# Block ends of a gated FFN: ScalarE's order of squaring and rounding, the place of two weight transfers, and VectorE's order of a low half and some scales

## The chip, the cores and the metric

One NeuronCore of one Trainium2 chip runs the whole program. The metric is the device time of one execution in microseconds (us). The engines are TensorE (PE in the rows; PEld is its weight load), VectorE (DVE), ScalarE (ACT) and GpSimd (POOL). SyncE (SP) issues most DMA transfers; ScalarE issues some from its own queue (ACTq in the rows).

## The reference, cut to what matters

Two layers of a transformer block with two token streams (512 latent, 256 context tokens) and a conditioning vector:

```python
def swiglu(h, w_gate, w_up, w_down):
    return (jax.nn.silu(h @ w_gate) * (h @ w_up)) @ w_down
...
    sh_a, sc_a, ga_a, sh_f, sc_f, ga_f = jnp.split((silu_c @ w_mod + b_mod)[:, None, :], 6, axis=-1)
...
    x = x + ga_a * (o @ w_out)
    x = x + ga_f * swiglu(modulate(rms_norm(x, g_ffn), sh_f, sc_f), w_gate, w_up, w_down)
```

All is float32, `w_gate` and `w_up` are 1024 x 2816, `w_down` is 2816 x 1024, `w_mod` 1024 x 6144. The change touches the FFN alone (`swiglu`), and the part of `silu_c @ w_mod` that is computed during the FFN of layer 0.

## The kernel before, in words

**The FFN.** The hidden width is 22 tiles `f` of 128 features, in three chunks of 8, 8 and 6 (`CHUNKS`). For each tile of a chunk TensorE computes a gate unit into `acc[0]` and an up unit into `acc[1]` (`gate_up`); after the last tile of a chunk follows its down stage, eight down units `j` of 128 output features each (`dense` over the chunk's tiles, a step `k` per tile), which are added to the residual `x_t`. Layer 0 works on all 768 tokens, layer 1 only on the 512 latent ones. Every product is three float16 matmuls: weights and activations are split into a high and a low half, after scaling by powers of two.

**What the other engines do for a tile f.** ScalarE: squares of the gate and up weights two tiles ahead (`square_pair(f + 2)`), Silu of the gate unit, the high half of the product (`hidden[:, 0]`, semaphore `hid_hi`), then the high halves of the weights two tiles ahead (`round_pair(f + 2)`). VectorE: `prod` (silu times up), a chain of six small scale operations for the weights two tiles ahead (`scale_weights(f + 2)`, lines 1968 to 1979), then the low half of the product (`hidden[:, 1]`, L2062, semaphore `hid_lo`), which needs `hid_hi`. GpSimd makes the low halves of the weights (`split_pair`, L797 and L800).

**What they do for a down unit j.** SP loads its weights (`load_down`, three buffers, a load waits for the split of the unit three before). ScalarE squares them (`square_down(j)`, L1548); TensorE sums the squares over partitions by one small matmul (`sum_down`, L981); VectorE makes a scale of the sum and multiplies the weights by it (`scale_down(j)`, L2000 to L2012); ScalarE rounds them to the high half (`round_down(j)`, L1557) while GpSimd makes the low ones (`split_down(j)`, L814 and L816, semaphore `down_ready`). TensorE waits for `down_ready` at the head of each unit. The first three units are prepared during the last three tiles of the chunk. From then on TensorE's program has the sum for unit j + 2 inside unit j, ahead of step 3:

```python
                            if k == 3 and 1 <= j < KT - 2:
                                sum_down(r + 2)
```

so in unit 1, ahead of step 3, TensorE waits until ScalarE has squared unit 3. Step 0 of unit 0 needs the low half of the last tile but one, and its last step that of the last tile (`hidden_tile`).

**The late modulation (layer 0 only).** Twenty pieces of `silu_c @ w_mod` are computed by VectorE during the FFN of layer 0. The weights come in chunks of 1 MB (`late_chunk`), issued from ScalarE's queue ahead of and behind the Silu of a tile; pieces 0 to 11 have one chunk, pieces 12 to 19 two. There are two buffers, so an issue waits (`mod_half`) until VectorE has worked through the chunk that lay there before, and what is queued behind the issue on ScalarE waits with it. VectorE works through a piece after the tile's product (`late_modulation`, L2092 and L2094, 16 operations). The pieces of tiles 7 and 15 (numbers 7 and 14), the last tiles of chunks 0 and 1, VectorE does in the down stage, after residual 6; their chunks are issued at tiles 7 and 15 like the others.

**Order.** Each engine's program is written out in order by hand, with counting semaphores between them; nothing is reordered at run time.

Of the kernel before, what the change touches and what calls it, by code (L numbers as in the profile page):

```python
# [34 lines left out]
DEPTH = 2  # L35
GRID_W, ROWS = 64, 8
HD = 64
FT = 22
CHUNKS = [8, 8, 6]
# [17 lines left out]
N_LATE_GATE = KT // 2  # L57
LATE_AT = [f for f in range(FT) if f not in (12, 21)]
LATE_IN_DOWN = {0: 7, 1: 15}
LATE_STEPS = [KT * 2] * len(LATE)  # L60
UNITS_PER_LAYER = 16 + KT + sum(2 * n + KT for n in CHUNKS)

# [144 lines left out]
def trunk(nc, x, c, ctx, c_ctx, w_mod, b_mod, norm_attn, norm_ffn, w_in, qk_norm, sink, rpb, w_out,  # L207
# [4 lines left out]
    with ExitStack() as stack:  # L212
# [201 lines left out]
        def u_pair(l, f, s):  # L414
            ch = sum(f >= sum(CHUNKS[:c + 1]) for c in range(len(CHUNKS)))
            return u_gate(l, ch) + 2 * (f - sum(CHUNKS[:ch])) + s

        ring = []
        for ll in range(DEPTH):
            ring += [(u_in(ll) + j, 2) for j in range(16)]  # L420
            ring += [(u_mod(n), 1) for n in range(len(ATTN_MOD) if ll == 0 else 0)]
            ring += [(u_out(ll) + j, 6) for j in range(KT)]
        ring_of = {u: r for r, (u, _) in enumerate(ring)}

        def n_down(l, ch, j):

            return (l * len(CHUNKS) + ch) * KT + j

        def u_of_down(r):

            return u_down(r // (len(CHUNKS) * KT), r // KT % len(CHUNKS)) + r % KT

        def landed(u):

            r = ring_of[u]
            return 16 * sum(loads for _, loads in ring[r % 2:r + 1:2])
# [399 lines left out]
        def _(pe):  # L836
# [146 lines left out]
            for l in range(DEPTH):  # L983
# [232 lines left out]
                for ch, n in enumerate(CHUNKS):  # L1216
                    f0 = sum(CHUNKS[:ch])
                    pe.wait_ge(resid, 32 * l + KT * (ch + 1) - 1)
                    def late_modulation(i):

                        pe.wait_ge(mod_step, sum(LATE_STEPS[:i + 1]))
                        _, _, tiles, streams = LATE[i]
# [79 lines left out]
        def _(sc):  # L1302
# [55 lines left out]
            for l in range(DEPTH):  # L1358
# [162 lines left out]
                def square_pair(f):  # L1521

                    loads = sum(home(p) == home(f) for p in range(f + 1)) + l * sum(home(p) == home(f) for p in range(FT))
                    for s in range(2):
                        sc.wait_ge(pair_in[home(f)], 32 * loads)
                        if l or f or s:
                            sc.wait_ge(weight_sq, 2 * (l * FT + f) + s)
                        sc.activation(squares_out[:, :], pair_raw[home(f)][:, s, :, :].rearrange("p k n -> p (k n)"), ACT.Square,  # L1528
                                      accum_out=weight_sum[:, 2 * f + s:2 * f + s + 1]).then_inc(weight_sq, 1)
# [12 lines left out]
                def square_down(ch, j, l=l):  # L1542

                    r, n = n_down(l, ch, j), CHUNKS[ch]
                    sc.wait_ge(down_in[r % 3], 16 * (r // 3 + 1))
                    if r:
                        sc.wait_ge(down_sq, r)
                    sc.activation(squares_down[:, 0:n * P], down_raw[r % 3][:, 0:n, :].rearrange("p k n -> p (k n)"), ACT.Square,  # L1548
                                  accum_out=down_sum[:, r % 4:r % 4 + 1]).then_inc(down_sq, 1)

                def round_down(ch, j, l=l):

                    r, n = n_down(l, ch, j), CHUNKS[ch]
                    sc.wait_ge(down_scaled, r + 1)
                    if r >= 4:
                        sc.wait_ge(unit_done, u_of_down(r - 4) + 1)
                    sc.activation(down_w[r % 4][:, 0, 0:n, :], down_raw[r % 3][:, 0:n, :], ACT.Copy).then_inc(down_hi, 1)  # L1557
# [32 lines left out]
                for ch, n in enumerate(CHUNKS):  # L1590
                    f0 = sum(CHUNKS[:ch])
                    for f in range(f0, f0 + n):
                        if f >= f0 + n - 3:
                            square_down(ch, f - (f0 + n - 3))
                        if f + 2 < FT:
                            square_pair(f + 2)
                        if l == 0 and f in LATE_AT:
                            late_chunk(LATE_AT.index(f), 0)
                        sc.wait_ge(unit_done, u_pair(l, f, 0) + 1)
                        sc.activation(silu_g[:, 0:w], acc[0][:, 0:w], ACT.Silu, scale=weight_scale[:, 2, 2 * f:2 * f + 1]  # L1600
                                      ).then_inc(silu_done, 1)
                        if f >= f0 + n - 2:
                            round_down(ch, f - (f0 + n - 2))
                        if l == 0 and f in LATE_AT:
                            late_chunk(LATE_AT.index(f), 1)
                        sc.wait_ge(prod_done, l * FT + f + 1)
                        sc.activation(hidden[:, 0, f - f0, 0:w], prod[:, 0:w], ACT.Copy, scale=2.0 ** -11).then_inc(hid_hi, 1)  # L1607
                        if f == f0 + n - 1:
                            round_down(ch, 2)
                        if f + 2 < FT:  # L1610
                            round_pair(f + 2)
                    if ch < len(CHUNKS) - 1 or l == DEPTH - 1:
                        square_down(ch, 3)
                        for j in range(3, KT):
                            if j + 1 < KT:
                                square_down(ch, j + 1)
                            round_down(ch, j)

            for t in range(0, 4, 2):
                sc.wait_ge(y_ps, t + 1)  # L1620
# [4 lines left out]
        def _(ve):  # L1625
# [129 lines left out]
            for l in range(DEPTH):  # L1755
# [208 lines left out]
                def scale_weights(f):  # L1964

                    n, cols = l * FT + f, slice(2 * f, 2 * f + 2)
                    ve.wait_ge(weight_ps, n + 1)
                    ve.tensor_scalar(weight_bits[:, :].bitcast(I32), mod_ps[:, 0:2].bitcast(I32), 24, 23, ALU.logical_shift_right,
                                     ALU.logical_shift_left).then_inc(scale_bits, 1)
                    ve.wait_ge(scale_bits, n + 1)  # L1970
                    ve.tensor_scalar(weight_scale[:, 0, cols], weight_bits[:, :], 2.0 ** 50, 2.0 ** -63, ALU.mult, ALU.max
                                     ).then_inc(scale_back, 1)
                    ve.wait_ge(scale_back, n + 1)
                    ve.tensor_scalar(weight_scale[:, 2, cols], weight_scale[:, 0, cols], act_scale[:, l, 1:2], None, ALU.mult)
                    ve.reciprocal(weight_scale[:, 1, cols], weight_scale[:, 0, cols]).then_inc(weight_scaled, 1)  # L1975
                    ve.wait_ge(weight_scaled, n + 1)
                    ve.tensor_scalar(prod_scale[:, f:f + 1], weight_scale[:, 1, 2 * f:2 * f + 1], act_scale[:, l, 2:3], 2.0 ** -32,
                                     ALU.mult, ALU.mult)
                    ve.scalar_tensor_tensor(out=hid_scale[:, f:f + 1], in0=weight_scale[:, 2, 2 * f:2 * f + 1], scalar=2.0 ** 43,
                                            in1=weight_scale[:, 2, 2 * f + 1:2 * f + 2], op0=ALU.mult, op1=ALU.mult  # L1980
                                            ).then_inc(hid_scaled, 1)
# [67 lines left out]
                for ch, n in enumerate(CHUNKS):  # L2049
                    f0 = sum(CHUNKS[:ch])  # L2050
                    def product(f):
                        n = l * FT + f
                        if n:
                            ve.wait_ge(hid_lo, n)
                        ve.wait_ge(unit_done, u_pair(l, f, 1) + 1)
                        ve.wait_ge(silu_done, n + 1)
                        ve.scalar_tensor_tensor(out=prod[:, 0:w], in0=acc[1][:, 0:w], scalar=prod_scale[:, f:f + 1],  # L2057
                                                in1=silu_g[:, 0:w], op0=ALU.mult, op1=ALU.mult).then_inc(prod_done, 1)
                        if f + 2 < FT:
                            scale_weights(f + 2)  # L2060
                        ve.wait_ge(hid_hi, n + 1)
                        ve.scalar_tensor_tensor(out=hidden[:, 1, f - f0, 0:w], in0=hidden[:, 0, f - f0, 0:w], scalar=-2.0 ** 11,  # L2062
                                                in1=prod[:, 0:w], op0=ALU.mult, op1=ALU.add).then_inc(hid_lo, 1)

                    def add_late(i):

# [7 lines left out]
                    def late_modulation(i):  # L2074
# [4 lines left out]
                        for h, (which, half) in enumerate(LATE_HALVES):  # L2079
# [3 lines left out]
                            for k in range(KT):  # L2083
                                for b in range(streams):
                                    step = sum(LATE_STEPS[:i]) + KT * half + streams * k + b
                                    if k:
# [12 lines left out]
                    for f in range(f0, f0 + n):  # L2099
# [5 lines left out]
                        if l == 0 and f - 2 in LATE_AT:  # L2105
                            add_late(LATE_AT.index(f - 2))
                        if l == 0 and f in LATE_AT and f not in LATE_IN_DOWN.values():
                            late_modulation(LATE_AT.index(f))
# [18 lines left out]
                    for j in range(KT):  # L2127
# [4 lines left out]
                        if l == 0 and j == 6:  # L2132
                            late_modulation(LATE_AT.index(LATE_IN_DOWN[ch]))

# [53 lines left out]
```

## Time and profile before

| | |
|---|---|
| median of 3 runs | 1769.37 us (1766.54 to 1769.83) |
| profiled execution, its time | 1770.69 us |
| its span, first to last instruction | 1768.9 us |
| TensorE busy | 1655.5 us, 94% of the span |
| VectorE, ScalarE, GpSimd busy | 60%, 43%, 44% |
| mean granted TensorE clock | 0.98 of full speed |

Times inside the profile count from the start of the span. A busy TensorE is one that has matmuls under way; the granted clock says at which speed: 1.00 is 2.4 GHz and 0.50 is 1.2 GHz, and a value between is a mean over the stretch.

### The profile page before, as it was taken

The page shows a single profiled execution, that of the slowest core. Times are in us where ns is not written, and L with a number is a line of the kernel's source. Part 1 is how long each engine was busy: PE and PEld are TensorE (multiplying, and loading weights), DVE is VectorE, ACT ScalarE, POOL GpSimd, SP SyncE. Part 2 cuts the span into 40 slices and gives each one's busy share as a digit, 9 for nine tenths or more (in the row PEclk, how much of TensorE's full clock was granted, in tenths as well). Part 3 has the DMA queues.
Part 4 walks back from the last instruction along what each step waited for, and adds up shares of the span by engine and source line. Part 5 has one row for each costly group of instructions (what it writes and reads, how often), then busy time and mean ns, then how long its engine had stood idle before and what let it go on. Part 6 is the DMA issues. An engine that isn't in the chain of part 4 may idle for free.

```text
span 1768.9 us, 28583 instructions
## 1 busy us (share of the span) xinstructions
PE 1655.5 (94%) x11013; PEld 1123.6 (64%) x11013; DVE 1062.5 (60%) x2071; ACT 755.3 (43%) x1362; POOL 781.4 (44%) x576
## 2 busy tenths in 40 slices
PE   7999989978989999999999989997988899999998
PEld 3688878867856656665566657886876543443444
DVE  4534499895468973668448754458995515315334
ACT  3222378874143341343323223226874455255242
POOL 2244345653523443344333343442335467466463
PEclk9999999999989999999999999999999999999999
DMA  9345453313135522344326222553003242243222
GB/s 322 46 120 141 125 134 93 91 49 87 33 95 156 154 61 84 96 153 133 96 72 217 78 63 57 141 132 99 11 2 105 62 131 84 72 131 91 64 84 84
DMA packets 317285, 179.17 MB, mean 101 GB/s; under 512 B 88526, under 2 KB 310494, under 8 KB 317150
## 3 DMA queue, kind: packets, MB, share of 16 engines
q1 hardware_dynamic: 284542, 143.63, 29.6%
q10 hardware_dynamic: 32608, 33.71, 5.9%
q8 instruction: 88, 1.44, 0.3%
q14 instruction: 47, 0.39, 0.1%
HBM read 158.97 MB, written 2.83 MB: 91 GB/s over the span
## 4 chain that ended last, share of the span: by engine, by line
PE 48%; DVE 15%; issue 4%; ACT 3%; DMA 1%; SPq 1%; ACTq 0%; POOL 0%; DVEq 0%
PE acc L940 44%; DVE mod_acc L2094 5%; DVE stat L1888 1%; DVE prob_t L1902 1%; DVE mod_acc L2092 1%; DVE act L1726 1%; DVE scaled_ffn L1740 1%; DVE prod L2057 1%; DVE hidden L2062 1%; PE side L1129 1%; DMA mod_chunk<-in_w_mod 1%; ACT prob_t L1490 0%; ACT pair_w L1539 0%; DVE o_sum L1914 0%; PE small L1228 0%
## 5 line engine op out<-in xcount | busy, mean ns | idle before, releaser
L940 PE MATMUL acc<-act,pair_w 128*128 128x512 f16 x3168 | 580.8, 345 | 7.4 <-ACT act L1354 4.2
L940 PEld LDWEIGHTS acc<-act,pair_w 128*128 128x128 f16 x3168 | 307.9, 98 | 269.3 <-DVE act L1726 10.1
L940 PE MATMUL acc<-act,split_w 128*128 128x512 f32 (+1 forms) x1920 | 377.9, 354 | 10.7 <-DVE act L2028 4.5
L940 PEld LDWEIGHTS acc<-act,split_w 128*128 128x128 f32 x1920 | 307.0, 189 | 63.9 <-DVE act L2028 6.9
L940 PE MATMUL acc<-hidden,down_w 128*128 128x512 f16 (+1 forms) x1056 | 253.3, 349 | 6.7 <-ACT silu_g L1600 4.1
L797 POOL TENSOR_SCALAR pair_raw<-pair_raw,weight_scale 128x1024 f32<-128x1024 f32 x88 | 108.5, 1233 | 324.2 <-ACT pair_w L1539 324.2
L2094 DVE SCALAR_TENSOR_TENSOR mod_acc<-mod_chunk,silu_c,mod_acc 128x256 f32<-128x256 f32 x280 | 193.7, 734 | 4.0
L800 POOL TENSOR_TENSOR pair_w<-pair_raw,pair_w 128x1024 f16<-128x1024 f32 x88 | 192.1, 2183 | 7.3
L689 POOL TENSOR_SCALAR split_w<-raw_w 128x1024 fp32r<-128x1024 f32 x72 | 78.1, 1085 | 259.1 <-PE acc L940 165.3
L692 POOL TENSOR_TENSOR split_w<-raw_w,split_w 128x1024 fp32r<-128x1024 f32 x72 | 173.0, 2402 | 6.0
L2057 DVE SCALAR_TENSOR_TENSOR prod<-acc,prod_scale,silu_g 128x768 f32<-128x768 f32 (+1 forms) x44 | 38.9, 884 | 218.0 <-PE acc L940 212.3
L940 PEld LDWEIGHTS acc<-hidden,down_w 128*128 128x128 f16 x1056 | 101.8, 99 | 93.0 <-issue 5.6
L1468 ACT ACTIVATE prob<-acc,stat,score_scale 128x768 f32<-128x768 f32 (+5 forms) x160 | 130.8, 817 | 60.9 <-DVE stat L1895 31.3
L940 PE MATMUL acc<-hidden,down_low 128*128 128x512 f16 (+1 forms) x528 | 155.2, 348 | 0.0
L1607 ACT ACTIVATE hidden<-prod 128x768 f16<-128x768 f32 (+1 forms) x44 | 32.4, 736 | 236.7 <-DVE prod L2057 236.7
L1888 DVE TENSOR_REDUCE stat<-acc 128x1 f32<-128x768 f32 (+5 forms) x160 | 117.1, 732 | 10.5 <-PE acc L1113 6.1
L1112 PE MATMUL acc<-ks,qs 128*128 128x256 f16 (+1 forms) x384 | 92.0, 271 | 32.3 <-ACT prob L1468 30.2
L1539 ACT ACTIVATE pair_w<-pair_raw,weight_scale 128x1024 f16<-128x1024 f32 x88 | 95.9, 1137 | 16.4 <-DVE weight_scale L1975 16.4
L1751 DVE SCALAR_TENSOR_TENSOR x_t<-acc,down_gate,x_t 128x512 f32<-128x512 f32 x72 | 45.4, 658 | 92.2 <-PE acc L940 91.9
L1600 ACT ACTIVATE silu_g<-acc,weight_scale 128x768 f32<-128x768 f32 (+1 forms) x44 | 34.6, 786 | 144.5 <-PE acc L940 99.9
L1528 ACT ACTIVATE squares_out<-pair_raw 128x1024 bf16<-128x1024 f32 x88 | 92.4, 1050 | 8.3 <-DMA pair_raw<-in_w_up 4.3
L1113 PE MATMUL acc<-ks,qs 128*128 128x256 f16 (+1 forms) x384 | 89.1, 268 | 0.0
(221 smaller groups left out, 2390.3 us busy)
## 6 DMA issues: line engine op xcount, KB each, us to landing
mod_chunk<-in_w_mod ACTq DMA_DIRECT2D x28, 1024.0 KB, 5.0
pair_raw<-in_w_gate SPq DMA_DIRECT2D x44, 512.0 KB, 3.7
pair_raw<-in_w_up SPq DMA_DIRECT2D x44, 512.0 KB, 4.8
raw_w<-in_w_in SPq DMA_DIRECT2D x64, 256.0 KB, 3.8
raw_w<-in_w_mod SPq DMA_DIRECT2D x24, 512.0 KB, 4.2
raw_w<-in_w_down SPq DMA_DIRECT2D x20, 512.0 KB, 4.2
mod_start<-in_w_mod SPq DMA_DIRECT2D x8, 1024.0 KB, 11.3
ks<-q_split SPq DMA_DIRECT2D x64, 96.0 KB, 2.4
```

Source lines behind the costliest of these rows:

```text
L689: pool.tensor_scalar(split_w[slot][:, 0, 0:n, :], raw_w[slot][:, 0:n, :], 1.0, 0.0, ALU.mult, ALU.add).then_inc(hi_w, 1)
L692: pool.tensor_tensor(split_w[slot][:, 1, 0:n, :], raw_w[slot][:, 0:n, :], split_w[slot][:, 0, 0:n, :].bitcast(F32), ALU.subtract).then_inc ...
L797: pool.tensor_scalar(raw, raw, weight_scale[:, 1, 2 * f + s:2 * f + s + 1], 0.0, ALU.mult, ALU.add).then_inc(weight_mul, 1)
L800: pool.tensor_tensor(w[:, s, 1, :, :], raw, w[:, s, 0, :, :], ALU.subtract).then_inc(pair_ready, 1)
L940: mm = pe.matmul(acc[slot][:, a:b], own, moving[:, part == 1, k, a:b], start=(k == 0 and part == 0), stop=(k == n - 1 and part == 1))
L1112: pe.matmul(out_, q, ks[:, s["k"], 0, k0:k0 + size], start=True, stop=False)
L1113: mm = pe.matmul(out_, q, ks[:, s["k"], 1, k0:k0 + size], start=False, stop=not masks)
L1468: sc.activation(prob[g % 3][:, 1 - s["sink"]:1 + n], src, ACT.Exp, bias=stat[:, 1, i:i + 1], scale=score_scale[:, 0, gi:gi + 1], accum_out ...
L1528: sc.activation(squares_out[:, :], pair_raw[home(f)][:, s, :, :].rearrange("p k n -> p (k n)"), ACT.Square, accum_out=weight_sum[:, 2 * f ...
L1539: sc.activation(pair_w[home(f)][:, s, 0, :, :], pair_raw[home(f)][:, s, :, :], ACT.Copy, scale=weight_scale[:, 1, 2 * f + s:2 * f + s + 1] ...
L1888: ve.reduce_max(stat[:, 0, i:i + 1], src, AX_X).then_inc(top, 1)
L2094: s = ve.scalar_tensor_tensor(**kw, in1=kw["out"], op0=ALU.mult, op1=ALU.add)
```

## The change

It has three parts. (1) At the last tile of a chunk ScalarE squares down unit 3 right after the last high half, ahead of rounding unit 2 and of rounding the next weights, instead of after both (not in the last chunk of layer 0, where other code does it). (2) The chunks of late pieces 7 and 14 are no longer issued at tiles 7 and 15, but in the down stage, after ScalarE has rounded unit 5. (3) At the last tile of a chunk VectorE makes the low half ahead of `scale_weights(f + 2)`, instead of after it.

```diff
+LAST_OF_CHUNK = [sum(CHUNKS[:ch + 1]) - 1 for ch in range(len(CHUNKS))]
...
-                        if l == 0 and f in LATE_AT:
+                        late = l == 0 and f in LATE_AT and f not in LATE_IN_DOWN.values()
+                        if late:
                             late_chunk(LATE_AT.index(f), 0)
                         sc.wait_ge(unit_done, u_pair(l, f, 0) + 1)
                         sc.activation(silu_g[:, 0:w], acc[0][:, 0:w], ACT.Silu, scale=weight_scale[:, 2, 2 * f:2 * f + 1]
                                       ).then_inc(silu_done, 1)
                         if f >= f0 + n - 2:
                             round_down(ch, f - (f0 + n - 2))
-                        if l == 0 and f in LATE_AT:
+                        if late:
                             late_chunk(LATE_AT.index(f), 1)
                         sc.wait_ge(prod_done, l * FT + f + 1)
                         sc.activation(hidden[:, 0, f - f0, 0:w], prod[:, 0:w], ACT.Copy, scale=2.0 ** -11).then_inc(hid_hi, 1)
                         if f == f0 + n - 1:
+                            if ch < len(CHUNKS) - 1 or l == DEPTH - 1:
+                                square_down(ch, 3)
                             round_down(ch, 2)
                         if f + 2 < FT:
                             round_pair(f + 2)
                     if ch < len(CHUNKS) - 1 or l == DEPTH - 1:
-                        square_down(ch, 3)
                         for j in range(3, KT):
                             if j + 1 < KT:
                                 square_down(ch, j + 1)
                             round_down(ch, j)
+                            if l == 0 and j == 5:
+                                late_chunk(LATE_AT.index(LATE_IN_DOWN[ch]), 0)
+                                late_chunk(LATE_AT.index(LATE_IN_DOWN[ch]), 1)
...
-                        if f + 2 < FT:
+                        if f + 2 < FT and f not in LAST_OF_CHUNK:
                             scale_weights(f + 2)
                         ve.wait_ge(hid_hi, n + 1)
                         ve.scalar_tensor_tensor(out=hidden[:, 1, f - f0, 0:w], in0=hidden[:, 0, f - f0, 0:w], scalar=-2.0 ** 11,
                                                 in1=prod[:, 0:w], op0=ALU.mult, op1=ALU.add).then_inc(hid_lo, 1)
+                        if f + 2 < FT and f in LAST_OF_CHUNK:
+                            scale_weights(f + 2)
```

## Rows read from the trace of the kernel before

**Rows 1.** Waits of TensorE in layer 0's FFN: total us, times, longest.

```profile
PE acc L940 <- ACT silu_g L1600: 4.1, 1, 4.1
PE side L981 <- ACT squares_down L1548: 2.5, 3, 2.1
...
PE acc L940 <- DVE hidden L2062: 0.8, 1, 0.8
```

**Rows 2.** The same view, in layer 1's FFN and tail.

```profile
PE side L981 <- ACT squares_down L1548: 6.8, 2, 3.4
PE acc L940 <- DVE hidden L2062: 1.9, 2, 1.0
```

**Rows 3.** Windows after four waits: busy us by engine, granted clock, DMA share, GB/s.

```profile
649.00:656.00 7.00, 6.81 (x43) 4.12 (x44) 3.09 (x7) 3.38 (x7) 3.17 (x2) 1.00 0.28 79
...
836.72:842.30 5.58, 5.57 (x19) 2.59 (x20) 5.15 (x7) 0.90 (x1) 2.13 (x1) 0.52 0.72 230
...
1496.90:1501.00 4.10, 4.10 (x13) 1.51 (x14) 1.94 (x5) 2.96 (x4) 1.72 (x2) 0.58 0.43 128
...
1628.00:1634.20 6.20, 6.20 (x16) 2.24 (x17) 1.94 (x5) 3.24 (x5) 3.17 (x2) 0.52 0.28 85
```

**Rows 4.** Timeline of ScalarE, layer 1, end of chunk 0: start, us, operation.

```profile
1486.08 0.63 ACT L1607 ACTIVATE hidden<-prod 128x512 f16<-128x512 f32 x1 [0.84 <-DVE prod L2057]
...
1493.63 2.17 ACT L1539 ACTIVATE pair_w<-pair_raw,weight_scale 128x1024 f16<-128x1024 f32 x2
1495.71 1.04 ACT L1548 ACTIVATE squares_down<-down_raw 128x1024 bf16<-128x1024 f32 x1
```

**Rows 5.** Timeline of VectorE, same place.

```profile
1488.22 1.86 DVE L1979 SCALAR_TENSOR_TENSOR hid_scale<-weight_scale 128x1 f32<-128x1 f32 x1
1490.00 0.68 DVE L2062 SCALAR_TENSOR_TENSOR hidden<-hidden,prod 128x512 f16<-128x512 f16 x1
...
1491.35 1.28 DVE L2012 SCALAR_TENSOR_TENSOR raw_w<-raw_w,down_scale,hid_share 128x1024 f32<-128x1024 f32 x1
```

**Rows 6.** Timeline of TensorE, same place.

```profile
1490.74 0.60 PE L940 MATMUL acc<-hidden,down_w 128*128 128x512 f16 x2 [0.96 <-DVE hidden L2062]
...
1496.90 0.18 PE L981 MATMUL side<-down_sum,ones 128*128 128x1 bf16 x1 [3.39 <-ACT squares_down L1548]
...
1503.80 0.17 PE L981 MATMUL side<-down_sum,ones 128*128 128x1 bf16 x1
...
1509.00 0.17 PE L981 MATMUL side<-down_sum,ones 128*128 128x1 bf16 x1
```

**Rows 7.** Timeline of GpSimd, same place.

```profile
1487.94 2.12 POOL L816 TENSOR_TENSOR down_w<-raw_w,down_w 128x1024 f16<-128x1024 f32 x1
...
1493.81 2.12 POOL L816 TENSOR_TENSOR down_w<-raw_w,down_w 128x1024 f16<-128x1024 f32 x1
```

**Rows 8.** Timeline of VectorE, layer 1, tile 20: a low half without `scale_weights` ahead.

```profile
1719.03 1.08 DVE L2062 SCALAR_TENSOR_TENSOR hidden<-hidden,prod 128x512 f16<-128x512 f16 x1 [0.70 <-ACT hidden L1607]
```

**Rows 9.** Timelines of TensorE, ScalarE and VectorE, layer 0, end of chunk 1.

```profile
836.73 1.46 PE L940 MATMUL acc<-hidden,down_w 128*128 128x512 f16 x4 [4.07 <-ACT silu_g L1600]
...
835.77 0.90 ACT L1600 ACTIVATE silu_g<-acc,weight_scale 128x768 f32<-128x768 f32 x1 [7.91 <-DVEq L2097]
...
841.39 1.02 DVE L2057 SCALAR_TENSOR_TENSOR prod<-acc,prod_scale,silu_g 128x768 f32<-128x768 f32 x1 [0.25 <-DVE mod_acc L2094]
...
843.32 0.96 DVE L2062 SCALAR_TENSOR_TENSOR hidden<-hidden,prod 128x768 f16<-128x768 f16 x1
```

**Rows 10.** Timeline of VectorE, layer 0, end of chunk 0.

```profile
642.00 0.96 DVE L2062 SCALAR_TENSOR_TENSOR hidden<-hidden,prod 128x768 f16<-128x768 f16 x1
```

**Rows 11.** Late chunks: landing times; ScalarE's unit 5 and VectorE's piece 14.

```profile
DMA to landing us min/median/max: 4.8/5.0/9.1
...
876.29 1.06 ACT L1557 ACTIVATE down_w<-raw_w 128x1024 f16<-128x1024 f32 x1 [5.73 <-DVE raw_w L2012]
...
895.78 0.34 DVE L2092 TENSOR_SCALAR mod_acc<-mod_chunk,silu_c 128x256 f32<-128x256 f32 x1
```

## The prediction, made before the change was run

> **What bounds the kernel now.** I read first the shares of the engines: TensorE is busy for 94% of the span, so an edit pays only where TensorE stands still or runs at its low clock. Then the waits of TensorE alone. In the FFN of both layers there are three kinds, all at the ends of chunks [rows 1, 2]: for the Silu (4.1 us, once), for the squares of a down unit (2.5 us in layer 0, of which one wait is 2.1; 6.8 us in layer 1, two waits), and for the low half of the last tile (0.8 us once, and 1.9 us in two). Behind its norm the FFN has no others, so I take the stretches between to move as a block with TensorE. Then the timelines around these waits, engine by engine, to see what ends each; and last the granted clock in windows behind them, since a wait may cost more than itself: after the 4.07 us wait the clock stood at 0.52 for 5.6 us, after the two 3.4 us waits at 0.58 for 4.1 us and 0.52 for 6.2 us, after the 2.1 us wait at 1.00 [rows 3]. At 0.58, 4.10 us of work at the full 2.4 GHz loses 4.10 x 0.42 = 1.7 us; the other two lose 6.20 x 0.48 = 3.0 and 5.58 x 0.48 = 2.7.
>
> **Part 1, squares of unit 3 first.** In layer 1, chunk 0, ScalarE is done with the high half at 1486.08 + 0.63 = 1486.71 [rows 4], then stands until VectorE has scaled unit 2 (1491.35 + 1.28 = 1492.63 [rows 5]), rounds it, rounds the next weights (1493.63, 2.17 us) and only then squares unit 3 (1495.71, 1.04 us) [rows 4]; TensorE waits 3.39 us for this [rows 6]. Moved ahead, the 1.04 us fall into the empty 5.9 us and are over by about 1488, more than 4 us before TensorE asks. The wait goes whole, and with it the low clock behind it. Layer 1: 3.39 + 1.7 and 3.4 + 3.0, together 11.5 us. Layer 0, chunk 0: 2.1 us, no clock. Chunk 2 of layer 1 shows no such wait [rows 2] and gains nothing.
>
> **Part 3, low half ahead of the scales.** In layer 1 the low half started only at 1490.00, because the last of the six scale operations took 1.86 us for one column [rows 5]; it ended with GpSimd's subtraction, 1487.94 + 2.12 [rows 7]. Moved ahead, the low half can start at 1486.7. What GpSimd may cost it there is bounded from both sides: nothing, 0.68 us long as now; or 1.08 us, as at tile 20, which has no scales ahead of it [rows 8]; or held until the subtraction begins at 1487.94. All of these end before TensorE's last step of unit 0 (it stood 0.96 us up to 1490.74 [rows 6], so it is there at 1489.8). The wait goes: 2 x 0.96 = 1.9 us.
>
> The GPSIMD Engine Reference of the Trainium skill (1. Specifications, the row on SBUF interfaces) says that GpSimd shares its SBUF interfaces with VectorE and contends with VectorE instructions that read two SBUF inputs or run in a two-port mode. The low half reads two SBUF inputs. This speaks against the move: by the rule it can be held for a whole subtraction, 2.1 us, if it comes just after one began; the 0.4 us at tile 20 is the only case that the trace has. Even so it would end at 1486.7 + 2.1 + 0.7 = 1489.5, and the sum stays.
>
> In layer 0 the move is worth nothing: at chunk 1 the low half starts 843.32 - (841.39 + 1.02) = 0.91 us after the product's end [rows 9]. ScalarE's high half, 0.63 us for 512 columns [rows 4], takes at most 0.95 for 768 in proportion, so it fills that gap, and the scales ran under its cover. The low half at 642.00 [rows 10] and the 0.8 us wait for it stay. Now the scales (about 0.9 us) stand behind the low half and push the scaling of unit 2 back by as much; in layer 0 a unit takes 7.8 us (six matmuls a step at 6.81 / 43 [rows 3], eight steps), which covers it.
>
> **What is late next in layer 1.** Free of both waits, TensorE is at step 3 of unit 1 at 1496.90 - 3.39 - 0.96 = 1492.55, and at unit 2 five steps of 5.20 / 8 later (5.20 us a unit, 1503.80 to 1509.00 [rows 6]), at 1495.8. Unit 2's low weights were ready at 1493.81 + 2.12 = 1495.93 [rows 7]. The scales now run while GpSimd subtracts, and some of them will be held until its end, pushed to about 1490.6 by the low half; then the scaling of unit 2 starts at about 1491.7 instead of 1491.35, and the weights are ready at 1496.3. That is a new wait of 0.5 us, with the hand-over 0.6. From below: nothing, if the scales slip through (done by 1488.4). From above: 1.6 us, if scales and scaling are held once more, 1.5 us in all. I take 0.6 at both boundaries, since the hold is what the row shows: -1.2 us. The squares of unit 4, behind the rounding of unit 2 and of the next weights, end at 1493.0 + 1.0 + 2.17 + 1.2 = 1497.4; TensorE asks at 1495.8 + 0.6 + 1.95 = 1498.4.
>
> **Part 2, the chunks.** At tile 15 ScalarE stood 7.91 us at the issue of a chunk, waiting for VectorE, with the Silu behind it; TensorE waited 4.07 us for this Silu [rows 9]. With the issue gone the Silu is done before TensorE's up unit, and the down stage starts at 836.73 - 4.07 = 832.66. But its last step of unit 0 needs the low half of tile 15, and the product of tile 15 starts at 841.39 because VectorE itself is at a late piece until then [rows 9]; nothing of the change shortens that. TensorE does seven steps of 0.97 us, stands from 839.5 and goes on at 844.3: a wait of 4.8 us in place of 4.07. Before, it was at that step at 836.73 + 7 x 0.97 + 2.7 = 846.2. So 1.9 us are won, and 0.2 for the small wait for squares there [rows 1]; if the clock falls behind the new wait as behind the three above, the mean of their losses, 2.5 us, is paid again: 1.9 + 0.2 - 2.5 = -0.4. The ends: +2.1 without low clock, -0.9 with the longest.
> At tile 7 no wait for an issue stands in the rows; taking it away gains nothing. In the new place the issue is behind the rounding of unit 5 (876.29 + 1.06 = 877.4 [rows 11]); the two chunks of piece 14 are first read at 895.78. 18.4 us are there for a landing of 5.0 us in the median and 9.1 at most [rows 11]: no cost.
>
> **Sum.** 11.5 + 2.1 + 1.9 - 1.2 - 0.4 = 13.9 us. The profiled execution would go from 1770.7 to 1756.8; it lies 1.3 us above the median of the runs, and from 1769.4 the forecast is 1755.5 us.
>
> **The rivals.**
> *A stall of the same kind one unit later.* The squares of unit 4 have 1.0 us in hand. If VectorE's held operations or the load of unit 4 eat that, TensorE waits in unit 2 and the clock falls again. At worst all 11.5 us of part 1 in layer 1, less the 1.2 counted, come back: gain 3.6, 1765.8 us; half of it, about 1760.6. For it: in the rows the chain is long and VectorE's holds are 1 to 2 us. Against: the margin is there even with the hold counted.
> *The Silu's wait won in full.* If the low half of tile 15 came by 839.5, the boundary would give 4.1 + 2.7 + 0.2 = 7.0 instead of -0.4: 1748.1 us. Against it stands the 841.39, released by VectorE's own work.
> *The clock falls behind short waits too.* The three short waits that remain (0.8 at 643, 0.6 twice) would cost up to 3.0 each: gain 4.9, 1764.5 us. TensorE: Matmul & The Clock Gate, in the Trainium skill (What's actually happening), takes the reduced clock as the default that activity lifts, so that any idling is a risk. The rows speak against it for short waits: 1.00 behind 2.1 us [rows 3].
> *The transfers in the new place are late: slower.* Two chunks together behind unit 5 land late, VectorE does piece 14 late, and residual 7 and the product of tile 16 wait behind it. It starts to cost at 18.4 us of landing, microsecond for microsecond, and ends slower than before by 0.2% at 18.4 + 13.9 + 3.5 = 36 us: 1773 us. The longest landing is 9.1 us [rows 11]. The Trainium skill (Trainium Kernel Development and Optimization, Key Constraints) has all queues share the same 16 DMA engines; by it the chunks and SP's loads slow each other, which points this way.
>
> **How the numbers follow.** Chances: the forecast 0.74, the stall one unit later 0.12, the clock 0.06, the Silu in full 0.05, late transfers 0.03. The forecast's own ends: 13.9 + 1.2 + 2.5 = 17.6 and 13.9 - 2.0 - 0.5 = 11.4, so 1751.8 to 1758.0, and with the scatter of the runs shown (up to 2.8 us) 1750 to 1760. The range reaches on to 1749 and, for half of the stall one unit later, to 1762; outside lie the Silu in full, the clock, the worst of the stall and the late transfers, some 0.2. A measurement of this kernel tells 0.2%, 3.5 us, from no change. Faster 0.90: the forecast, the Silu, and most of the stall and the clock; the same 0.07: their worst, which leave 3.6 and 4.9 us less the -0.9 - (-0.4) at tile 15; slower 0.03.
>
> **What would show it.** Right: no wait of TensorE for squares in unit 1 in either layer; low halves in layer 1 that start by 1488 less the shift, while those of layer 0 keep their distance to the product; a wait for the low half of about 4.8 us at the end of chunk 1 of layer 0, with the clock near 0.5 behind it; in layer 1 a wait below 1.6 us at the head of unit 2 and the clock at 1.00. Wrong: waits for the squares of unit 4, low clock in layer 1's down stages, or a product of tile 15 that comes much earlier against its up unit.

## The result, and the profile after

The changed kernel took 1754.93 us (median of 5 runs, 1750.78 to 1757.68), the kernel before 1769.37 us beside it (5 runs). The ratio is 0.9921, with a 95% interval of 0.9904 to 0.9937: faster by 14.4 us or 0.8%. The forecast was 1755.5 us. The profiled execution took 1754.04 us, its span 1752.2 us against 1768.9; the mean granted clock is again 0.98.

TensorE's waits after, first in the stretch with layer 0's FFN, then in the one with layer 1's (total us, times, longest); line numbers have moved by a few against the kernel before:

```profile
PE acc L941 <- DVE hidden L2068: 5.6, 2, 4.9
...
PE side L982 <- ACT squares_down L1549: 0.2, 1, 0.2
```

```profile
PE acc L941 <- POOL down_w L817: 0.6, 2, 0.3
...
PE acc L941 <- ACT silu_g L1602: 0.2, 1, 0.2
```

Beside [rows 1, 2]: the waits for squares, 9.3 us in all, are down to 0.2, in the last chunk of layer 0; the waits for the low half in layer 1 are gone; the 4.1 us for the Silu has become a wait of 4.85 us for the low half at the end of the same chunk, seven steps later. New are two waits of 0.3 us for GpSimd's split. The timeline of TensorE at the ends of layer 0's chunks 0 and 1 and at unit 2 of layer 1's chunk 0 shows three of those that are left (the second 0.3 us is at chunk 1 of layer 1):

```profile
642.07 0.82 PE L941 MATMUL acc<-hidden,down_w 128*128 128x512 f16 x4 [0.79 <-DVE hidden L2068]
...
841.15 1.46 PE L941 MATMUL acc<-hidden,down_w 128*128 128x512 f16 x4 [4.85 <-DVE hidden L2068]
...
1492.05 0.60 PE L941 MATMUL acc<-hidden,down_w 128*128 128x512 f16 x2 [0.29 <-POOL down_w L817]
```

ScalarE at the end of layer 1's chunk 0, where [rows 4] stood: the square of unit 3 now follows the high half directly and is over 5 us before ScalarE has anything else to do.

```profile
1481.90 0.63 ACT L1609 ACTIVATE hidden<-prod 128x512 f16<-128x512 f32 x1 [0.82 <-DVE prod L2063]
1482.43 1.04 ACT L1549 ACTIVATE squares_down<-down_raw 128x1024 bf16<-128x1024 f32 x1
...
1488.72 1.06 ACT L1558 ACTIVATE down_w<-raw_w 128x1024 f16<-128x1024 f32 x1 [5.16 <-DVE raw_w L2018]
```

VectorE there ([rows 5] before): the low half follows the high half at once; the scale operations stand behind it, and one of them, on 128 x 2 values, takes 2.06 us.

```profile
1482.56 0.77 DVE L2068 SCALAR_TENSOR_TENSOR hidden<-hidden,prod 128x512 f16<-128x512 f16 x1 [0.70 <-ACT hidden L1609]
...
1484.30 2.06 DVE L1980 TENSOR_SCALAR weight_scale<-weight_scale,act_scale 128x2 f32<-128x2 f32 x1
...
1487.41 1.28 DVE L2018 SCALAR_TENSOR_TENSOR raw_w<-raw_w,down_scale,hid_share 128x1024 f32<-128x1024 f32 x1
```

GpSimd there ([rows 7] before): the first row is the subtraction that held VectorE, the second the one that TensorE waits for.

```profile
1484.21 2.12 POOL L817 TENSOR_TENSOR down_w<-raw_w,down_w 128x1024 f16<-128x1024 f32 x1
...
1489.86 2.13 POOL L817 TENSOR_TENSOR down_w<-raw_w,down_w 128x1024 f16<-128x1024 f32 x1
```

Windows of TensorE behind the 4.85 us wait, and over ten microseconds behind the two 0.3 us waits (us, busy us of PE, PEld, DVE, ACT and POOL, granted clock, DMA share, GB/s). The clock stands at 0.50 for 2.9 us in layer 0 and at 1.00 in layer 1's whole FFN (1402 to 1751), where [rows 3] had 0.58 and 0.52.

```profile
841.15:844.00 2.85, 2.85 (x9) 1.33 (x10) 2.64 (x13) 0.00 (x0) 0.00 (x0) 0.50 0.00 0
844.00:847.00 3.00, 3.00 (x20) 1.84 (x19) 1.31 (x5) 2.99 (x3) 2.90 (x2) 0.96 0.00 0
1492.05:1502.00 9.95, 9.95 (x48) 4.54 (x49) 7.89 (x13) 4.39 (x7) 6.42 (x5) 1.00 0.38 108
1617.55:1628.00 10.45, 10.45 (x51) 4.76 (x52) 7.89 (x13) 5.89 (x9) 6.92 (x5) 1.00 0.38 109
```

To set the stages of all kernels side by side, I measured in each profile from the start of VectorE's product of a chunk's last tile to the start of the first product of the next chunk; for chunk 1 of layer 0 from the product of tile 14, since VectorE is late at tile 15 (all in us, from VectorE's timeline):

| kernel | layer 0 chunk 0 | layer 0 chunk 1 | layer 1 chunk 0 | layer 1 chunk 1 |
|---|---|---|---|---|
| before | 76.78 | 97.62 | 58.35 | 59.60 |
| the change | 74.51 | 96.86 | 52.75 | 52.74 |
| part 1 alone | 74.51 | 96.11 | 53.12 | 53.12 |
| part 2 alone | 78.46 | 98.12 | 59.56 | 58.26 |
| part 3 alone | 79.38 | 98.54 | 58.59 | 59.51 |
| parts 1 and 3 | 74.51 | 96.60 | 52.72 | 52.74 |
| scales last | 74.51 | 96.75 | 53.22 | 53.23 |
| tile 14 free | 74.51 | 91.05 | 52.74 | 52.72 |
| tile 14 free, scales last | 74.51 | 91.05 | 53.23 | 53.23 |
| tile 14 free, without part 2 | 74.51 | 91.05 | 52.71 | 52.73 |

The change wins 2.27 + 0.76 + 5.60 + 6.86 = 15.5 of the 16.7 us between the two spans. Of the rest, 1.0 us lies ahead of the first product of layer 0's FFN (520.63 before, 519.66 after), where nothing was changed. Of each kernel there is one profile, and the stage of layer 0's chunk 1 holds a loss of clock that differs from profile to profile (last section).

### The profile page after: what moved, and what is told of

Its sections match the earlier page's. It is cut to its first block, busy times and chain, and to the rows that moved or that the text cites. A ratio compares the mean times of both kernels' runs of the same rounds, so it can differ in the third digit from the quotient of the medians.

```text
span 1752.2 us, 28583 instructions
## 1 busy us (share of the span) xinstructions
PE 1649.6 (94%) x11013; PEld 1123.6 (64%) x11013; DVE 1066.8 (61%) x2071; ACT 755.6 (43%) x1362; POOL 784.2 (45%) x576
## 4 chain that ended last, share of the span: by engine, by line
PE 48%; DVE 14%; issue 3%; ACT 2%; DMA 1%; SPq 1%; POOL 1%; ACTq 0%; DVEq 0%; POOLq 0%
PE acc L941 44%; DVE mod_acc L2102 5%; DVE stat L1894 1%; DVE prob_t L1908 1%; DVE mod_acc L2100 1%; DVE act L1732 1%; DVE scaled_ffn L1746 1%; DVE prod L2063 1%; DVE hidden L2068 1%; PE side L1130 1%; DMA mod_chunk<-in_w_mod 1%; ACT prob_t L1491 1%; DVE o_sum L1920 0%; PE side L930 0%; PE small L1229 0%
## 5 line engine op out<-in xcount | busy, mean ns | idle before, releaser
L941 PE MATMUL acc<-hidden,down_w 128*128 128x512 f16 (+1 forms) x1056 | 249.0, 345 | 6.5 <-DVE hidden L2068 5.6
```

What stands on the lines that cost most here:

```text
L941: mm = pe.matmul(acc[slot][:, a:b], own, moving[:, part == 1, k, a:b], start=(k == 0 and part == 0), stop=(k == n - 1 and part == 1))
```

## The experiments

**One part at a time.** *Part 1 alone* keeps only the moved `square_down(ch, 3)`:

```diff
                         if f == f0 + n - 1:
+                            if ch < len(CHUNKS) - 1 or l == DEPTH - 1:
+                                square_down(ch, 3)
                             round_down(ch, 2)
...
-                        square_down(ch, 3)
```

> Part 1 alone (squares of unit 3 first). My account, by the rows of before: the waits for squares go in layer 0, chunk 0 (2.1 us) and in layer 1 (3.4 us twice), and the low clock behind the two long ones (1.7 and 3.0 us) goes with them, 13.6 us in all, about 0.992 of before. The waits for the low half stay: 0.76 in layer 0, 0.96 twice in layer 1; and no new wait comes at unit 2 of layer 1, since TensorE is there 0.96 us later than in the whole change. Rival, a stall that only moves one unit on: the waits for squares show up in unit 2, and no more than 4 us are won (0.998).

Measured: 1755.49 us (4 runs), ratio 0.9927 (0.9909 to 0.9945). All waits for squares are gone. TensorE's waits in layer 0's FFN, and in layer 1's:

```profile
PE acc L940 <- ACT silu_g L1600: 4.1, 1, 4.1
...
PE acc L940 <- DVE hidden L2063: 0.8, 1, 0.8
```

```profile
PE acc L940 <- DVE hidden L2063: 2.0, 2, 1.0
```

So part 1 alone carries the whole gain: 5.2 and 6.5 us in layer 1, 2.3 at chunk 0 of layer 0. Its four stages add up to 276.86 us, and so do those of the whole change.

*Part 2 alone* keeps only the moved issues of the two late chunks:

```diff
-                        if l == 0 and f in LATE_AT:
+                        late = l == 0 and f in LATE_AT and f not in LATE_IN_DOWN.values()
+                        if late:
...
+                            if l == 0 and j == 5:
+                                late_chunk(LATE_AT.index(LATE_IN_DOWN[ch]), 0)
+                                late_chunk(LATE_AT.index(LATE_IN_DOWN[ch]), 1)
```

> Part 2 alone (late chunks of tiles 7 and 15 issued in the down stage). My account: at the end of chunk 1 of layer 0 the 4.1 us wait for the Silu turns into a wait of about 4.8 us for the low half, released by VectorE's own late piece, and behind it the old wait for squares, which do not come earlier, takes what is left; time 1.000 of before within 1 us. Rival, the issue was the whole cause: the wait goes and up to 7 us are won (0.996), and the product of tile 15 starts sooner behind its up unit.

Measured: 1769.67 us (10 runs), ratio 1.0005 (0.9994 to 1.0016): no change. The Silu is in time, and TensorE stands 4.8 us for the low half instead. The squares did not take what was left, as I had it: of the waits below 2.1 us are at chunk 0 and 0.2 in the last chunk. The clock took it, 2.9 us behind the 4.8 us wait (0.74 granted over 11 us from 847.63).

```profile
PE acc L940 <- DVE hidden L2066: 5.6, 2, 4.8
...
PE side L981 <- ACT squares_down L1548: 2.3, 2, 2.1
```

*Part 3 alone* keeps only VectorE's new order at the last tile of a chunk:

```diff
-                        if f + 2 < FT:
+                        if f + 2 < FT and f not in LAST_OF_CHUNK:
                             scale_weights(f + 2)
                         ve.wait_ge(hid_hi, n + 1)
...
+                        if f + 2 < FT and f in LAST_OF_CHUNK:
+                            scale_weights(f + 2)
```

> Part 3 alone (low half ahead of the scales). My account: the 0.96 us waits for the low half go in layer 1, but TensorE then only comes sooner to the squares of unit 3, which wait for the scaling of unit 2, which is now 0.4 us later in layer 1 and 0.9 us later in layer 0. So the waits for squares grow: to about 4.7 us in layer 1 and 3.0 us in layer 0, and the time is 2 to 3 us longer than before, more if the clock falls behind the 3 us wait (1.001 to 1.003). Rival, the part is worth what its own waits show: 1.9 us won (0.999), waits for squares as before.

Measured: 1773.63 us (7 runs), ratio 1.0025 (1.001 to 1.0039): slower by 4.0 us, the 2 to 3 expected and, as the expectation left open, some clock behind the 3.0 us wait (1.8 us lost). In layer 0's FFN and in layer 1's TensorE now waits for squares:

```profile
PE side L982 <- ACT squares_down L1549: 5.5, 2, 3.0
```

```profile
PE side L982 <- ACT squares_down L1549: 8.9, 2, 4.5
```

The two waits for the low half in layer 1 (2 x 0.96) are gone, and the waits for squares have grown from 3.4 to 4.45 us each: as long as the square of unit 3 stands behind the rounding of unit 2, what comes earlier at step 7 of unit 0 is waited for in unit 1. In layer 0 the scales no longer run under the cover of the high half and push the scaling of unit 2 back, and with it that square (2.1 to 3.0 us at chunk 0, and 2.5 at chunk 1, where 0.2 stood). Part 3 pays only beside part 1.

*Parts 1 and 3, without part 2*, are the two edits above together.

> Parts 1 and 3 together, without part 2 (the late chunks are issued at tiles 7 and 15 as before). By the account of the profiles: no wait for squares and no wait for the low half in layer 1, a wait of 0.2 to 0.6 us for GpSimd's split at the head of unit 2 in layer 1, and at the end of chunk 1 of layer 0 TensorE's wait of 4.1 us for the Silu as before. The whole change gained 0.8 us at that boundary, so this kernel is about 1756 us, ratio 0.992 to 0.994. By the rival (the three parts need each other, and part 3 costs without the chunks moved) it is 1760 us or more.

Measured: 1754.25 us (4 runs), ratio 0.9919 (0.9901 to 0.9936), the same as the whole change; the Silu's wait of 4.1 us is back and costs no more than the low half's did. Beside part 1 alone, part 3 wins 0.4 us at each of layer 1's chunks. At layer 0's chunk 1 the stage is 0.5 longer, which is the clock: 2.1 us were lost behind the Silu's wait, and 1.5 with part 1 alone.

**Who makes TensorE wait at tile 15?** *Tile 14 free*: the whole change, with tile 14 instead of tile 12 left without a late piece, so that VectorE is not late at tile 15. The same twenty pieces are computed.

```diff
-LATE_AT = [f for f in range(FT) if f not in (12, 21)]
+LATE_AT = [f for f in range(FT) if f not in (14, 21)]
```

> The whole change, and the late pieces 12 and 13 done at tiles 12 and 13 instead of 13 and 14, so that VectorE has no late piece at tile 14. My account, that the 4.85 us wait at the end of chunk 1 of layer 0 is VectorE's lateness and nothing else: the product of tile 15 follows its up unit at once, the wait of 4.85 us goes, the low clock behind it too, some 6 us less than the whole change, 0.988 of before. Rival, ScalarE's order or the transfers set that wait as well: it stays above 2 us and the time is within 2 us of the whole change (0.992).

Measured: 1746.25 us (4 runs), ratio 0.988 (0.9857 to 0.9902). VectorE's timeline at tile 15:

```profile
830.54 1.02 DVE L2063 SCALAR_TENSOR_TENSOR prod<-acc,prod_scale,silu_g 128x768 f32<-128x768 f32 x1 [4.46 <-PE acc L941]
832.47 0.96 DVE L2068 SCALAR_TENSOR_TENSOR hidden<-hidden,prod 128x768 f16<-128x768 f16 x1 [0.91 <-ACT hidden L1609]
```

The product now waits for TensorE and not for a late piece, the 4.85 us wait is gone, and the stage is 5.8 us shorter than after the change. So the wait was VectorE's own lateness.

*Tile 14 free, without part 2*: parts 1 and 3 and the line above, the chunks issued at tile 15 as before.

> Parts 1 and 3 with tile 14 instead of tile 12 left without a late piece, and without part 2: the chunks of piece 14 are issued at tile 15, ahead of and behind its Silu. With tile 14 free VectorE has worked through the buffers' earlier chunks some 10 us sooner, so if the 4.07 us wait for the Silu was only VectorE's lateness seen through ScalarE's queue, the issue no longer waits, the Silu is in time and the time is that of the whole change with tile 14 free: about 1746 to 1748 us, ratio 0.986 to 0.990. Part 2 is then worth nothing in this version either. If the place of the issue matters by itself, the wait for the Silu stays at 2 to 4 us and the time is 1750 to 1755 us, ratio 0.990 to 0.993.

Measured: 1749.65 us (4 runs), ratio 0.9899 (0.9876 to 0.9923). The time is above my 1746 to 1748 and just short of the rival's 1750; by itself it does not tell the two apart, the trace does. ScalarE's timeline at tile 15, with its own queue's issues (ACTq):

```profile
824.26 0.37 ACTq L1587 DMA_DIRECT2D mod_chunk<-in_w_mod  x1
...
825.27 0.88 ACT L1601 ACTIVATE silu_g<-acc,weight_scale 128x768 f32<-128x768 f32 x1
825.55 0.37 ACTq L1587 DMA_DIRECT2D mod_chunk<-in_w_mod  x1
```

Both issues go out without a wait and the Silu follows at once (7.91 us of waiting before, [rows 9]). The stage is 91.05 us with and without part 2, to the hundredth. So the wait for the Silu was VectorE's lateness too, seen through ScalarE's queue, and part 2 wins nothing in any of the three settings tried. The 2.3 us between the two profiles lie between the layers, where nothing was changed: from the last product of layer 0's FFN to the first of layer 1's are 406.6 us with part 2 and 409.2 without, and 406.6 to 409.8 over the ten profiles.

**Who sets unit 2 in layer 1?** *Scales last*: the whole change, with the scales moved once more, behind the scaling of unit 2.

```diff
-                        if f + 2 < FT and f in LAST_OF_CHUNK:
-                            scale_weights(f + 2)
...
+                        if f + 2 < FT and f in LAST_OF_CHUNK:
+                            scale_weights(f + 2)
```

> The whole change, and at the last tile of a chunk the scales of the weights two tiles ahead stand behind the scaling of down unit 2 as well, no longer ahead of it. If the wait of 0.3 us at the head of unit 2 in layer 1 comes from the held scales, as the prediction has it, the scaling of unit 2 starts about 2.5 us earlier and no wait of TensorE for GpSimd's split is left there; 0.6 us in all, which the profile shows and the time cannot. By the rival (GpSimd's own row of subtractions sets the end of unit 2's split) the wait stays at 0.3 us. The scales come later by about 1.3 us in both layers; they have room until the rounding of the next weights.

Measured: one run, 1755.61 us. My expectation was half right. The waits at unit 2 are gone, but the view of TensorE's waits in layer 1 shows two others for the same split, at the head of unit 1:

```profile
PE acc L941 <- POOL down_w L817: 2.2, 2, 1.1
```

VectorE's and GpSimd's timelines there:

```profile
1484.60 1.30 DVE L2018 SCALAR_TENSOR_TENSOR raw_w<-raw_w,down_scale,hid_share 128x1024 f32<-128x1024 f32 x1
...
1486.01 1.91 DVE L1977 TENSOR_SCALAR weight_scale<-weight_bits 128x2 f32<-128x2 f32 x1
```

```profile
1484.80 3.08 POOL L817 TENSOR_TENSOR down_w<-raw_w,down_w 128x1024 f16<-128x1024 f32 x1
```

Counted from the product of the chunk's last tile (1481.73 here, 1481.11 after the change), the scaling of unit 2 did start 3.4 us earlier, but 0.2 us ahead of GpSimd's subtraction for unit 1, which then took 3.08 instead of 2.12 us, and unit 1 came late. Each of layer 1's two chunks is 0.5 us longer than after the change. Neither of the two theories I wrote down had this.

*Tile 14 free, scales last* joins the two edits.

> The whole change with tile 14 instead of tile 12 left without a late piece, and with the scales behind the scaling of unit 2: the two edits in one. The two act at different places (end of chunk 1 of layer 0; unit 2 of layer 1), so the account gives their sum: about 0.5 us less than with tile 14 left free alone, which was 1746.25 us, so 1744 to 1748 us, ratio 0.986 to 0.990. If they disturb each other (the scales held behind the late piece), a wait for rounding of the weights two tiles ahead appears, and the time is 1750 us or more.

Measured: 1748.3 us (4 runs), ratio 0.9888 (0.9873 to 0.9903). The stages are those of the two edits, as the account gives, only that the second loses 0.5 us a chunk where I had it win. Tile 14 free alone has the lowest median, though the intervals overlap.

## Why the prediction was right, step by step

**Part 1** was forecast at 11.5 us in layer 1 and 2.1 at chunk 0 of layer 0. Alone it won 5.23 + 6.48 = 11.7 and 2.27. That the low clock goes with the wait is shown: the two waits are 6.8 us, the other 4.9 of the 11.7 came with the clock (4.7 forecast), which with part 1 alone is granted at 1.00 in layer 1's whole FFN.

**Part 3** was 1.9 less 1.2 for the new wait, 0.7 us. Beside part 1 it won 53.12 - 52.72 and 53.12 - 52.74, 0.8 us. The low half came as forecast: it started at 1482.56 with the high half's end, took 0.77 us (the ends were 0.68 and 1.08), and in layer 0 keeps its 0.91 us to the product's end. GpSimd cost it no more than 0.1 us there: what GpSimd had under way ended at 1480.66 + 2.13 = 1482.79. The held operation was there too (2.06 us), and the scaling behind it took 1.28 us as before and was not held again. The split of unit 2 ended at 1489.86 + 2.13 = 1491.99; this stage runs 4.19 us earlier than before (products of tile 7 at 1481.11 and 1485.30), so that is 1496.2 in the prediction's times, 1496.3 forecast. But TensorE stood 0.3 us there and not 0.6, because it had lost 0.3 before. What the working did not have is this second short delay, at the head of unit 1, too short for the view of waits. It shows in the starts of TensorE's matmuls:

```profile
1485.43 0.59 PE L941 MATMUL acc<-hidden,down_w 128*128 128x512 f16 x2
1485.86 0.38 PE L941 MATMUL acc<-hidden,down_low 128*128 128x512 f16 x1
1486.38 0.60 PE L941 MATMUL acc<-hidden,down_w 128*128 128x512 f16 x2
```

Two matmuls lie 1485.86 - 1485.43 = 0.43 us, one 0.22 us; between 1485.86 and 1486.38 are 0.52, so 0.3 are lost. The split of unit 1 ended at 1484.21 + 2.12 = 1486.33, 5.22 us behind the product of tile 7. With part 1 alone, where the low half keeps its old place, it ended at 1484.60, 4.80 us behind (product at 1479.80). The difference is GpSimd's operation ahead of the split, which met the low half in its new place and took 1.48 us, and for the next unit 1.05:

```profile
1482.76 1.48 POOL L815 TENSOR_SCALAR down_low<-raw_w 128x1024 f16<-128x1024 f32 x1
...
1488.79 1.05 POOL L815 TENSOR_SCALAR down_low<-raw_w 128x1024 f16<-128x1024 f32 x1 [2.46 <-DVE raw_w L2018]
```

With part 1 alone the same operation for unit 1 took 1.05:

```profile
1481.45 1.05 POOL L814 TENSOR_SCALAR down_low<-raw_w 128x1024 f16<-128x1024 f32 x1
```

So the term of the new wait held in its sum, by two small delays instead of one.

**Part 2** was put with the clock and the small wait at tile 15 to -0.4 us. The place, the engine and the length were right (4.8 forecast, 4.85 measured, and 4.83 with part 2 alone). The stage gave 0.8 instead: the clock behind the new wait cost 2.85 x 0.50 + 3.00 x 0.04 = 1.5 us and not 2.5. That makes 1.9 + 0.2 - 1.5 = 0.6. It is no gain of part 2: without it the stage is 0.3 us shorter still (96.60 against 96.86). What the working had wrong is the 1.9 us: it counts as won the 2.7 us of clock that the one profile before had lost here. Part 1 alone keeps the wait for the Silu and lost 1.5 us of clock behind it, as the whole change did behind its new wait (both have 0.86 granted over 11 us, from 834.30 and from 841.15). At this equal loss the stages are 96.11 and 96.86, and part 3 is worth nothing there: the exchange costs 0.75 us, about the 4.85 - 4.07 between the two waits. So the 0.76 us won against before were luck. Moved late chunks were no cost: of the 28 landings the longest is 9.9 us, where 18.4 were there.

```profile
DMA to landing us min/median/max: 4.8/5.0/9.9
```

**The sum.** Stages: 15.5 us won, 13.9 forecast (11.5 + 2.1 + 0.7 - 0.4). Most of the difference is the stage of tile 15 (0.76 against -0.4), and there the clock, a draw as the last section shows. That the median came within 0.6 us of the forecast is partly luck: the profile's stages gave 1.6 us more than was forecast, and the runs of the change lie between 1750.78 and 1757.68. Two slips of the working change nothing: six matmuls a step at 6.81 / 43 make a unit of 7.6 us, not 7.8 (the profile after has 7.83, from one sum to the next at 854.37 and 862.20), and the clock's worst, 4.9 - 0.5 = 4.4 us, lies above the 3.5 that were to count as the same.

**The rivals.** A stall one unit later did not come: the square of unit 4 in layer 1 started at 1491.77 and no wait for it is left. The short waits that remained (0.8 and 0.3 us) took no low clock; that any idling is a risk was an inference of the prediction, and waits up to 1.1 us do not bear it out. The Silu in full needed the low half of tile 15 by 839.5, which is 836.3 in the profile after (the product of tile 14 is 3.2 us earlier there), and it ended at 840.13 + 0.96 = 841.1. With tile 14 free it ends at 833.4, where the same count gives 837.5, and the stage is 97.62 - 91.05 = 6.6 us shorter than before: about the 7.0 of that rival, by another edit. Late transfers: none.

## What to carry to other kernels

Read the waits of the bound engine in the order in which its program meets them, and ask for each what the next one is: part 1 was worth 14 us because no wait of like length stood behind it, part 3 alone cost time because the next wait swallowed it, and part 2 exchanged one wait for a longer one, since both came from one late engine. Where a wait names an engine that was itself held in its queue, undo the holder's lateness (a late piece at another tile, 5.8 us) and not the queue's order. Price a wait of TensorE with the clock behind it, and as a spread; and before a loss of clock in one profile is counted as won, look at what another profile lost at the same place.

## What the runs showed of the hardware

**The loss of clock behind a wait is a draw.** I took 1.00 behind a 2.1 us wait in [rows 3] for a rule. With part 2 alone, the same 2.10 us wait at the same place was followed by a low clock, and the two 3.40 us waits of layer 1 had changed places, the first with the long loss and the second with the short one (windows behind the three waits):

```profile
650.79:656.00 5.21, 5.21 (x23) 2.65 (x24) 1.95 (x5) 3.25 (x5) 2.80 (x2) 0.67 0.35 102
1499.38:1506.00 6.62, 6.62 (x19) 2.46 (x20) 2.23 (x6) 3.24 (x5) 3.17 (x2) 0.56 0.28 79
1631.68:1636.00 4.32, 4.32 (x14) 1.71 (x15) 1.94 (x5) 3.16 (x5) 1.92 (x2) 0.62 0.45 121
```

That is 5.21 x 0.33 = 1.7, 6.62 x 0.44 = 2.9 and 4.32 x 0.38 = 1.6 us lost. I summed what the clock was short of 1.00 over 11 us behind each wait at the ends of chunks 0 and 1 of both layers. Over the ten profiles, every wait of 3 us and more was followed by a loss of 1.3 to 3.0 us, whatever its length; one of the three waits between 2.0 and 2.5 us was; and none of those up to 1.1 us was, where no longer one came behind. So a wait of 3 us and more is worth its length plus 1.3 to 3.0 us here. Runs of one kernel differ in their clock too: in the sixteen of the kernel before that were taken beside the parts alone, the mean granted clock lay between 0.977 and 0.984 and the time between 1765.0 and 1771.7 us; behind which waits, runs without a profile do not show.

**Some operations of VectorE and GpSimd hold one another to the end of an instruction.** After the change GpSimd's subtraction began at 1484.21 and VectorE's operation on 128 x 2 values at 1484.30: the latter took 2.06 us, until GpSimd's end; with tile 14 free, at a place where GpSimd was not at work, it took 0.23:

```profile
833.73 0.23 DVE L1980 TENSOR_SCALAR weight_scale<-weight_scale,act_scale 128x2 f32<-128x2 f32 x1
```

With the scales last the order was the other way round, VectorE's scaling at 1484.60 and GpSimd's subtraction at 1484.80, and it was GpSimd that took 3.08 us for 2.12: it ended at 1487.88, 1.98 us behind the scaling's end at 1485.90, as if it had begun there. SBUF — State Buffer, in the Trainium skill (SBUF: two separate sides), has the two share one pair of ports as an exclusive lock between a GpSimd operation and a VectorE operation that runs in a two-port mode or has two SBUF inputs: the one that starts first has it for its whole instruction, and the other is blocked. The rows of both kernels agree, 2.06 us for 0.23 in the one and 3.08 for 2.12 in the other; whether the operation on 128 x 2 values meets that condition by its mode, no run here shows. Not every operation is held: after the change one on 128 x 1 values took its 0.15 us while GpSimd's operation of 1488.79, shown above, was under way.

```profile
1489.45 0.15 DVE L2009 TENSOR_SCALAR down_scale<-down_scale 128x1 f32<-128x1 f32 x1
```

For a planner this means that bringing a VectorE operation forward can make GpSimd late.
